# Attention steps of an encoder layer reordered from head pairs to single heads, with the dilation-16 chunks spread between the others

### What is the reference?

```python
D_MODEL = 1024; BATCH = 8; SEQ = 4096; HEAD_DIM = 64; N_ATTN_HEADS = 12
DILATION_PATTERNS = ((128, 1), (512, 4), (2048, 16))
...
# dilated_band_attention: each query at position i attends to keys i + dilation*j, j in [-radius, radius]
...
    for window, dilation in DILATION_PATTERNS:
        o, lse = dilated_band_attention(q, k, v, dilation, window // (2 * dilation))
        outs.append(o)
        lses.append(lse)
    weights = jax.nn.softmax(jnp.stack(lses, axis=0), axis=0)
    attn = jnp.einsum("pbhs,pbhse->bshe", weights, jnp.stack(outs, axis=0))
    attn = attn.reshape(B, S, ATTN_WIDTH).astype(x.dtype)
```

### What was edited?

The list of steps is walked head by head. The 8 dilation-16 chunks of the very first head come first; from then on each query block of a head is the dilation-1 chunk, one dilation-16 chunk of the next head, and the dilation-4 chunk. The last head has no dilation-16 chunks between its blocks. POOL masks all 96 dilation-16 chunks. The store of a query block is made for each head by itself (64 partitions, 48 blocks per buffer) where it was made for both heads together, and the two buffers for numerators and inverses alternate from one head's block to the next. The loads of the next pair's queries and keys are put at block 1 of the first head of a pair, the loads of its values at blocks 2 to 7 of the second head. The matmuls, exponentials and masks are as many and as large as before.

```diff
--- before.py
+++ after.py
@@ -32,16 +32,21 @@
 
 
     steps = []
+
+    def wide(hp, h2, rp):
+        pieces = [(2 * rp + j, t, 64 * t, 64 * t + 192, 512 * j + 192 * t) for j in range(2) for t in range(2)]
+        steps.append(dict(kind=16, hp=hp, h2=h2, rp=rp, pieces=pieces))
+
+    for rp in range(8):
+        wide(0, 0, rp)
     for hp in range(6):
         for h2 in range(2):
-            for rp in range(8):
-                pieces = [(2 * rp + j, t, 64 * t, 64 * t + 192, 512 * j + 192 * t) for j in range(2) for t in range(2)]
-                steps.append(dict(kind=16, hp=hp, h2=h2, rp=rp, pieces=pieces))
-        for w in range(8):
-            for h2 in range(2):
+            for w in range(8):
                 pieces = [(0, t, max(512 * w, 128 * t - 64), min(512 * w + 512, 128 * t + 192), col)
                           for t, col in zip(range(4 * w - 1, 4 * w + 5), (0, 64, 256, 512, 768, 960)) if 0 <= t < 32]
                 steps.append(dict(kind=1, hp=hp, h2=h2, w=w, pieces=pieces))
+                if (hp, h2) != (5, 1):
+                    wide(hp + h2, 1 - h2, w)
                 pieces = [(r, t, max(128 * w, 128 * t - 64), min(128 * w + 128, 128 * t + 192), 256 * r + col)
                           for r in range(4) for t, col in zip(range(w - 1, w + 2), (0, 64, 192)) if 0 <= t < 8]
                 steps.append(dict(kind=4, hp=hp, h2=h2, w=w, pieces=pieces))
@@ -168,15 +173,14 @@
             say(("V", v))
             s = steps[v]
             if s["kind"] == 4:
-                u = (s["hp"] * 8 + s["w"]) * 2 + s["h2"]
+                u = (s["hp"] * 2 + s["h2"]) * 8 + s["w"]
                 say(("L", u))
-                later.append([1, ("M", u)])
-                if s["h2"]:
-                    later.append([2, ("ms", u // 2)])
-                    nx = s["hp"] + 1
-                    if nx < 6:
-                        if s["w"] == 1:
-                            wait_phase.append((nx // 2, ("pair", nx)))
+                later.extend([[1, ("M", u)], [2, ("ms", u)]])
+                nx = s["hp"] + 1
+                if nx < 6:
+                    if s["h2"] == 0 and s["w"] == 1:
+                        wait_phase.append((nx // 2, ("pair", nx)))
+                    if s["h2"]:
                         for i in range(4):
                             if s["w"] == min(2 * i + 2, 7):
                                 wait_phase.append((nx // 2, ("ldv", (nx, i))))
@@ -398,7 +402,7 @@
         N_POOLC = 13
 
 
-        on_pool = [s["kind"] == 16 and s["rp"] % 4 != 3 for s in steps]
+        on_pool = [s["kind"] == 16 for s in steps]
         mkP_no, mkD_no, pv_no, ring_no = [], [], [], []
         nP = nD = nV = 0
         for k, s in enumerate(steps):
@@ -582,7 +586,7 @@
                 elif kind == "V":
                     s = steps[x]
                     hp, h2, w, d = s["hp"], s["h2"], s["w"], s["kind"]
-                    u = (hp * 8 + w) * 2 + h2
+                    u = (hp * 2 + h2) * 8 + w
                     o = (4 + u % 2) * 512
                     vsl = slice(h2 * 64, h2 * 64 + 128)
                     p = pt[ring_no[x] % 4]
@@ -606,7 +610,6 @@
                         if w == 0:
                             last = index[(16, hp, h2, 7)]
                             e.wait_ge(t_mkP, mkP_no[last])
-                            e.wait_ge(t_mkD, mkD_no[last])
                             if h2 == 0:
                                 e.wait_ge(l_v16[hp % 2], 32 * (hp // 2 + 1))
                         for r in range(16):
@@ -660,7 +663,7 @@
             e.wait_ge(b_msq, 8)
             e.wait_ge(b_co, 16)
             for s_ in l_mst:
-                e.wait_ge(s_, 16 * 24)
+                e.wait_ge(s_, 16 * 48)
             for s_ in l_cost:
                 e.wait_ge(s_, 16 * 8)
 
@@ -781,12 +784,12 @@
                     src, p, _ = chunk_of(x)
                     e.activation(out=p, in_=src, func=AF.Exp, scale=0.125).then_inc(t_exp, 1)
                 elif kind == "L":
-                    hp, w, h2 = x // 16, x // 2 % 8, x % 2
+                    hp, h2, w = x // 16, x // 8 % 2, x % 8
                     num, den = (slice(0, 64), slice(64, 128)) if h2 == 0 else (slice(64, 128), slice(0, 64))
-                    r_ = rd[x // 2 % 2]
+                    r_ = rd[x % 2]
                     e.wait_ge(t_pv, pv_no[index[(4, hp, h2, w)]])
-                    if x >= 4:
-                        e.wait_ge(t_fin, x - 3)
+                    if x >= 2:
+                        e.wait_ge(t_fin, x - 1)
                     e.activation(out=r_[num, :], in_=bank(4 + x % 2)[den, :], func=AF.Ln).then_inc(t_ln, 1)
                     e.wait_ge(t_ln, x + 1)
                     e.activation(out=r_[num, :], in_=r_[num, :], func=AF.Exp, scale=-1.0).then_inc(t_rden, 1)
@@ -988,13 +991,13 @@
                     e.wait_ge(t_exp, x + 1)
                     e.tensor_tensor(out=p, in0=p, in1=m, op=ALU.mult).then_inc(t_mkD, 1)
                 elif kind == "M":
-                    num = slice(0, 64) if x % 2 == 0 else slice(64, 128)
+                    num = slice(0, 64) if x // 8 % 2 == 0 else slice(64, 128)
                     e.wait_ge(t_rden, x + 1)
-                    if x >= 4:
-                        e.wait_ge(l_mst[x // 2 % 2], 16 * (x // 4))
-                    e.tensor_tensor(out=ms[x // 2 % 2][num, :].rearrange("p (m r) -> p m r", r=16),
+                    if x >= 2:
+                        e.wait_ge(l_mst[x % 2], 16 * (x // 2))
+                    e.tensor_tensor(out=ms[x % 2][num, :].rearrange("p (m r) -> p m r", r=16),
                                     in0=bank(4 + x % 2)[num, :].rearrange("p (r m) -> p m r", r=16),
-                                    in1=rd[x // 2 % 2][num, :].rearrange("p (r m) -> p m r", r=16), op=ALU.mult).then_inc(t_fin, 1)
+                                    in1=rd[x % 2][num, :].rearrange("p (r m) -> p m r", r=16), op=ALU.mult).then_inc(t_fin, 1)
                 elif kind == "qk":
                     dve_rot(e, x)
                 elif kind == "vv":
@@ -1304,9 +1307,10 @@
                 elif kind == "qst":
                     store_qk(e, x)
                 elif kind == "ms":
-                    hp, w = divmod(x, 8)
-                    e.wait_ge(t_fin, 2 * x + 2)
-                    e.dma_start(out=mixTd.ap()[hp, :, w * 512:(w + 1) * 512], in_=ms[x % 2][:]).then_inc(l_mst[x % 2], 16)
+                    hp, h2, w = x // 16, x // 8 % 2, x % 8
+                    half = slice(h2 * 64, h2 * 64 + 64)
+                    e.wait_ge(t_fin, x + 1)
+                    e.dma_start(out=mixTd.ap()[hp, half, w * 512:(w + 1) * 512], in_=ms[x % 2][half, :]).then_inc(l_mst[x % 2], 16)
                 elif kind == "c6":
                     e.wait_ge(b_co, x + 1)
                     e.dma_start(out=mixTd.ap()[6 + x % 2, :, (x // 2) * 512:(x // 2 + 1) * 512], in_=co[x % 2][:]).then_inc(l_cost[x % 2], 16)
```

### Where does the old version spend its time?

The page is one execution under the profiler, slowest core; times in us unless marked ns, Lnnn a source line. Parts: engine busy times, 40 slices in busy tenths (PEclk is TensorE's granted clock), DMA queues, the critical chain, the costliest instruction groups (busy, mean ns, idle before and its releaser), DMA issues.

```text
span 2189.6 us, 43748 instructions; the slowest of 8 cores (2162.9 to 2189.6 us)
## 1 busy us (share of the span) xinstructions
PE 1918.4 (88%) x15296; PEld 1148.3 (52%) x15296; DVE 1166.0 (53%) x2024; ACT 868.4 (40%) x1245; POOL 482.8 (22%) x768
## 2 busy tenths in 40 slices
PE   3998699688989999884489999999999999999996
PEld 2554366356654545453155555555555555555562
DVE  6443256265564655553356464664646646465552
ACT  2332156355556677674133132331323323233230
POOL 9300232521224242132310201102011020110202
PEclk9999899799999999977799999999999999999998
DMA  9663868765683625253944453544635446353441
GB/s 192 188 184 105 213 139 193 131 161 135 120 166 62 134 59 117 66 75 84 218 137 167 131 190 112 180 159 133 193 117 178 152 137 197 117 176 120 145 145 58
DMA packets 242886, 311.24 MB, mean 142 GB/s; under 512 B 141040, under 2 KB 178032, under 8 KB 241776
## 3 DMA queue, kind: packets, MB, share of 16 engines
q1 hardware_dynamic: 172624, 249.70, 39.0%
q0 software_dynamic: 70048, 58.73, 14.1%
HBM read 261.19 MB, written 83.89 MB: 158 GB/s over the span
## 4 chain that ended last, share of the span: by engine, by line
PE 66%; DVE 11%; issue 8%; ACT 6%; DMA 4%; SPq 2%; POOL 1%; DVEq 0%; ACTq 0%; POOLq 0%
PE ps L719 14%; PE ps L702 10%; PE ps L708 10%; PE ps L488 8%; PE ps L580 5%; PE ps L680 5%; PE ps L637 4%; PE ps L495 2%; DVE d_tt L1079 2%; PE ps L620 2%; DMA d_mx<-mixTd 2%; DVE d_aT L1038 2%; DVE d_y L1060 2%; PE ps L604 1%; ACT c_pt L782 1%
## 5 line engine op out<-in xcount | busy, mean ns | idle before, releaser
L708 PE MATMUL ps<-d_x1T,d_wb 128*128 128x512 bf16 x1408 | 336.0, 380 | 28.4 <-DVE d_aT L1038 28.4
L702 PE MATMUL ps<-d_x1T,d_wb 128*128 128x258 bf16 x2816 | 346.3, 274 | 1.3 <-POOL d_x1T L1210 1.3
L860 ACT ACTIVATE d_tt<-ps,s_pp 128x512 f32<-128x512 f32 x176 | 136.8, 777 | 500.1 <-PE ps L702 500.1
L702 PEld LDWEIGHTS ps<-d_x1T,d_wb 128*128 128x128 bf16 x2816 | 275.3, 98 | 73.3 <-issue 1.5
L719 PE MATMUL ps<-d_wfo_b,d_aT 128*128 128x512 bf16 x1408 | 305.2, 379 | 0.0
L1079 DVE SCALAR_TENSOR_TENSOR d_tt<-ps,s_pp,d_tt 128x512 f32<-128x512 f32 x176 | 132.0, 750 | 193.2 <-ACT d_tt L860 193.2
L719 PEld LDWEIGHTS ps<-d_wfo_b,d_aT 128*128 128x128 bf16 x1408 | 137.7, 98 | 166.2
L708 PEld LDWEIGHTS ps<-d_x1T,d_wb 128*128 128x128 bf16 x1408 | 131.1, 97 | 173.1 <-issue 36.4
L989 DVE TENSOR_TENSOR c_pt<-c_pt,s_m 128x1024 bf16<-128x1024 bf16 (+1 forms) x192 | 140.3, 732 | 139.2 <-ACT c_pt L782 137.9
L580 PE MATMUL ps<-c_qt,c_kt 64*128 64x64 bf16 (+3 forms) x1992 | 172.7, 228 | 21.5 <-ACT c_pt L782 16.8
L782 ACT ACTIVATE c_pt<-ps 128x1024 bf16<-128x1024 f32 (+1 forms) x192 | 184.3, 989 | 12.7 <-PE ps L580 11.1
(11 more groups left out here) (128 smaller groups left out, 2565.7 us busy)
## 6 DMA issues: line engine op xcount, KB each, us to landing
d_wb<-wfis SPq DMA_DIRECT2D x176, 512.0 KB, 4.1
a_xf<-x SPq DMA_DIRECT2D x32, 512.0 KB, 5.8
p_xs<-xTd SPq DMA_DIRECT2D x64, 256.0 KB, 4.5
d_xr<-x SPq DMA_DIRECT2D x32, 512.0 KB, 7.4
x1d<-d_y POOLq DMA_DIRECT2D x32, 512.0 KB, 5.8
d_x1r<-x1d SPq DMA_DIRECT2D x32, 512.0 KB, 4.4
out<-d_y POOLq DMA_DIRECT2D x32, 512.0 KB, 4.1
wfis<-w_fi POOLq DMA_DIRECT2D x44, 256.0 KB, 8.6
```

What stands on the lines that cost most here:

```text
L702: i = e.matmul(bank(2 * (n % 2) + half, 258), lhsT=w[:, dc, 0:128], rhs=x1Ts[:, dc, half * 256: half * 256 + 258], start=(dc == 0), stop=( ...
L708: i = e.matmul(bank(4 + n % 2), lhsT=w[:, dc, 128:256], rhs=x1Ts[:, dc, 1:513], start=(dc == 0), stop=(dc == 7))
L860: e.activation(out=tt_[n % 3][:], in_=AP(ps, (n % 2) * 1024 + 1, [[4096, 128], [512, 2], [1, 256]]), func=AF.Identity, scale=pp[:, 72 + c ...
```

### How fast was the old version?

| | before |
|---|---|
| time, median of 3 runs | 2285.62 us (2187.86 to 2408.44) |
| profiled execution: time | 2191.17 us |
| profiled execution: span of the slowest core | 2189.6 us |
| PE busy in the span | 1918.4 us (88%) |
| DVE / ACT / POOL busy in the span | 1166.0 / 868.4 / 482.8 us |
| chain of waits that ended last, by engine | PE 66%, DVE 11%, issue 8%, ACT 6% |
| first and last scores matmul (line 580) | 258.4 to 1011.2 us |

### Did it help?

The kernel now needs 0.96% more time.

The changed kernel took 2209.9 us (median), the kernel before 2189.1 us in the same comparison: a ratio of 1.0096, 95% interval 1.0076 to 1.0116, so about 21 us more. The median of 2285.62 us in the table of before contains disturbed runs; all ratios leave such runs out, while the times in us are medians of all runs of a kernel, which such runs raise by at most 1.6 us from here on.

What follows compares the result with a forecast made beforehand. PE was taken to bound the fused stage, limiting the gain to its waits: 2191 us minus 26 (half of 51.5 us of waits) minus 4 (fewer clock dips) gave 2161 us, between 2115 and 2205 us.

Steps and rivals of the forecast that it cites:

- the even pace: Fused stage: one dilation-16 chunk in every three steps evens the rotation's pace; half of PE's 51.5 us of waits go, about 26 us.
- PE's 51.5 us of waits: Fused stage, PE's waits with an engine behind them: rotated projection 25.2 us, exponentials 16.8 us, numerators freeing a PSUM bank 9.5 us.
- bank reuse: PE's 9.5 us wait for numerators that free a PSUM bank; six steps until reuse instead of four, part of the 51.5 us.
- fewer dips of the clock: PE in the fused stage: fewer clock dips behind idle stretches, a few us more gain, 4 us in the sum.
- the wait for projection weights: PE's 13.5 us wait stays, because the piece of work needing the weights still stands directly behind the load.
- the forecast rival: Amid query blocks, POOL's masks slow DVE masks and rotations: 96 masks, some 0.5 us each, 2239 us; over 2% slower: 0.11.
- no engine comes near: Fused stage: PE busy 16.87 of 20 us in dilation-16 chunks, 20.00 in query blocks; ACT about 14.7, DVE 11 to 14.

### Why was the prediction wrong?

The prediction was a small gain, from 2191 us down to 2161 us; the time went up from 2189.1 to 2209.9 us, above the stated range and in the other direction.

**Main cause.** The new order itself makes PE wait longer, with the inverse of a block's denominator (L, two ACT activations) where it stands. Waits for exponentials rose from 20.8 to 27.2 us, for the copy of the values from 5.5 to 18.9 us and for the convolution's copy from 4.0 to 9.5 us, 25 us more in all, while the room that the order gives the banks of the numerators saved only 7 us. It is not POOL's masks: with these cut to one column, the new order still takes 19 us more than the old one (2197.2 against 2178.7 us). Going head by head, without the interleaving, makes about half of that (2187.8 us), and the interleaving the other half; with it comes the wait for the value copy (6.1 to 15.7 us, averaged over the cores).

What decides whether the order loses or gains is the place of L. It waits at the head of ACT's queue for value products and holds the next exponential back. With L, its product and its store one step later and nothing else changed, the new order took 2165.6 us, 44 us less, and the old one 2181.3 us, 7 us less. So the order costs 21 us with L in its place and gains some 16 us with L late. L held ACT as long in the old order (153.8 us of idle time in front of it) as in the new one (157.2 us; about 2 us when late). For 59 us of that in the old order and 56 us in the new (averages over the cores), the next exponential had its scores ready. So the place of L is not what the order adds, but what keeps the order's room in the banks from paying.

**What fails in the prediction is the even pace.** It said that the rotation comes late in stretches of dilation-16 chunks, and that with one such chunk in every three steps the pace evens out, so that half of PE's 51.5 us of waits (rotation 25.2, exponentials 16.8, bank reuse 9.5) would go. Even before the change only 9.8 us of these waits, all for the rotation, lay in the dilation-16 steps (by the scores that PE ran last before each wait); the other 41.7 us lay among the query blocks. In the changed kernel two of the three did not fall: rotation 23.8 us, exponentials 26.9 us. The waits for the two copies, which were not in the sum, rose. Spacing the chunks evenly in the list did not space out the waits. A direct test, with the projection and convolution pieces gathered where PE has the least to do, took 2245.2 us, 35 us more. The few us that were to come from fewer dips of the clock are missing as well: the mean granted clock of the stage fell from 0.94 to 0.92, and the same matmuls kept PE busy 5.7 us longer. Whether the clock makes those 5.7 us was not tested.

**Right in mechanism: the bank reuse.** The prediction said that a bank has six steps until its reuse instead of four, and that wait fell from 9.5 to 2.5 us. But this room is worth more than those 7 us, and the change does not use it. With the late L in the old order the bank wait rose from 9.5 to 44.6 us and ate up the gain (2181.3 us, a ratio of 0.997 to the kernel before); in the new order the same move cost 15.7 us of bank wait and still gave 2% (ratio 0.989 against 1.0096). Right, too, was that the wait for projection weights stays (13.5 and 14.5 us).

**POOL's masks: the forecast rival, real but small.** The prediction said that no engine comes near PE's 16.87 of 20 us in a stretch of dilation-16 chunks, and left out POOL's 15.01. Its strongest way to slower was POOL's masks slowing DVE amid the blocks, 48 us. They do slow it: a rotation's last operation took 1.46 us beside a mask instead of 0.29 us, and the 1024-wide DVE masks went from 774 to 884 ns on average (772 ns with POOL's masks cut to one column). But with this cut the new order fell only from 2209.9 to 2197.2 us, by 0.58%, and the old order, where DVE had a quarter of these masks, by 0.49%. So the masks make about 2 us of the loss of 21 us, within the intervals; the other 19 us are there without them. The masks cost most when they stand back to back: with the 8 chunks of a head together in front of its blocks the kernel took 2217.7 us, and 2187.8 us with the masks cut. There the interleaving is a help.

**What stays open.** With L out of the way, the waits for exponentials and value copies are still higher in the new order (19.1 and 15.0 us against 2.4 and 4.2 us), and which instruction makes them was not tested. In the changed kernel the value copy stands directly behind the product M (1.02 us) in DVE's queue in 13.0 of its 19.0 us of waits, averaged over the cores; no run moved it. Moving only the pieces does not measure L by itself. Gathered in the dilation-1 step, ahead of the value products that L awaits, they made 2245.2 us, with 178.7 us of idle time in front of L; but with L late the same pieces still cost 23 of these 35 us. Taken out of that step they made 2189.5 and 2190.3 us, with 66.0 us in front of L, but PE's idle time did not fall. In that run the scores of two heads run side by side, and their busy time fell by 20 us. A late L together with the pieces taken out was not tried.

### What carries over to other kernels?

When steps are reordered, follow for each engine's queue what stands directly behind an instruction that waits for another engine: here the wait held ready work behind it. The idle time in front of such an instruction does not tell what moving it will win: it was the same in both orders, and the same move gave 7 us in one and 44 us in the other. An order that gives a buffer more room is worth something only if the late consumer is moved into that room: here the reorder alone lost 1%, the later L alone gained 0.3%, and both together gained 1.1% on the kernel before. A sum of waits that shall vanish has to say for each where in the list it lies, which instruction comes earlier, and in which queue.

### What did the runs show of the hardware?

A small DVE operation on two SBUF inputs (128x128, 0.29 us) took 1.46 us when it started 0.33 us after the start of a POOL mask of 1.64 us: it ended 0.15 us after the mask. A neighbour that takes one operand from PSUM ran inside the same mask, at 530.47 us, in the 0.21 us that it takes elsewhere. Spread between the query blocks, 96 POOL masks cost the kernel 0.58%; in groups of eight back to back, 1.37%.

Scores matmuls of two heads, each on its own 64 of the 128 rows, overlapped when they stood one behind the other in PE's queue: 16 of them took 0.69 us, where the same 4 and 12 took 0.55 and 0.68 us apart. Over the fused stage the scores were busy for 154.2 us with 70 of 88 such pairs back to back and for 173.8 us with 23.
